# The end of a streaming encoder layer: a layer norm step of the last prompt tile put behind the samples' mean, and the samples' stores split over two queues

## Chip, cores and metric

The kernel runs on the 8 cores of one Trainium2 chip. Each core takes one prompt of 2048 frames and two sample streams of 32 frames; the cores exchange nothing. The metric is the device time of the slowest core, in microseconds. The engines of a core are TensorE (PE; its weight loads are PEld), VectorE (DVE), ScalarE (ACT), GpSimd (POOL) and SyncE (SP). Transfers are issued by an engine's queue (SPq, ACTq, POOLq) and carried out by the core's 16 DMA engines.

## The reference

One layer: a combined input projection, sliding-window attention for one half of the mixed columns and a gated linear recurrence (RG-LRU) for the other, an output projection, and a layer norm. The change touches only the last line of the layer.

```python
z = x @ w_in + b_in                       # x (B, T, 2048); split in q, k, v, gates, lru input
o_attn = _attn_prompt(q, k, v, sinks)     # or _attn_sample with the cached keys and values
h = _rglru(xc, h0, w_ga, b_ga, w_gx, b_gx, lam)
u = concat([o_attn * silu(g_attn), h * silu(g_lru)])
y = _layer_norm(DEEPNORM_ALPHA * x + u @ w_out, ln_g, ln_b)

def _layer_norm(y, g, b):
    mu = mean(y); var = mean(square(y - mu))
    return (y - mu) * rsqrt(var + LN_EPS) * g + b
```

It is computed for x_prompt (8, 2048, 2048) and x_sample (16, 32, 2048); the new key and value windows, conv inputs and hidden states are outputs too. All inputs and outputs are float32.

## The kernel before

Each engine has its own program (`prog_pe`, `prog_act`, `prog_dve`, `prog_pool`, `prog_sp`), in an order that is written out by hand, and the programs meet at semaphores (`Sig`). The kernel works in two passes p = 0 and 1 over 1024 prompt columns each; pass 1 also carries the 64 sample columns (two streams of 32). Within a pass come input projection, attention and recurrence, interleaved by the string table `HALVES`, and then the output projection with the layer norm, by tiles of 128 rows: `NTILE` is 8 in pass 0 and 9 in pass 1. Tile 8 of pass 1 (below: the samples' tile) holds the 64 sample rows twice: partitions 0 to 63 hold columns 0 to 1023 of the output, and partitions 64 to 127 columns 1024 to 2047, so its tile `yy[:, 0, 0:1024]` is 128 by 1024.

For every tile t the output projection runs in column groups of 512 (`y_part`, L680; four groups cg for a prompt tile, two for the samples' tile, in `y_samples`, L692). Then:

- VectorE evicts each group from PSUM with the residual added and its row sums (L1186), in order of cg. Directly after the eviction of cg = 0 of tile t it runs `tail(t - 1)`, the end of the layer norm of the tile before.
- VectorE sums the parts (L1193) and makes the negative mean (L1201). For the samples' tile a small matmul with the matrix `pair` adds the two halves between these two steps (L698).
- ScalarE takes the squares of the centred tile with their sum (L905), and the root of the variance (L911). For the samples' tile there is again a pair matmul (L698) between the two.
- `tail(t)` on VectorE (L1161 to L1176): the reciprocal of the root (L1164); the first affine step (L1170), (y + negative mean) * g over the whole width; the second affine step (L1175), * 1/root + b, in the parts that `store_parts` gives: one of 2048 columns for most tiles, two for the last tile of a pass (two of 512 columns for the samples' tile). Each part raises `tail_d`. `TAILS[k]` is the count of `tail_d` after tile k = 8p + t.
- SyncE stores each part when `tail_d` says so (L1345): a prompt tile with one DMA (L1347, 1 MB); the samples' tile with two DMAs of 64 partitions for each part (L1350), so four of 128 KB. At the end it waits for all stores.

`tail(8)`, the samples' own, runs last, after the loop over tiles. In pass 1 the order of VectorE around the change is so: eviction of cg = 0 of tile 8; reciprocal, first and second affine step of tile 7; eviction of cg = 1 of tile 8; sum, mean; reciprocal and affine steps of tile 8. Each engine starts its instructions in the order of its program, so a wait holds up all that stands behind it in that program. ScalarE issues no DMA anywhere in the kernel.

Of the kernel before, what the change touches and what calls it, by code (L numbers as in the profile page):

```python
# [301 lines left out]
def build():  # L302
# [136 lines left out]
    lnp_in = Sig(nc, "sample_ln_loaded")  # L439
    xr_in = [Sig(nc, "xr%d_loaded" % i) for i in range(4)]  # L440
    y_out = [Sig(nc, "y%d_stored" % i) for i in range(4)]
    k_out = Sig(nc, "k_stored")
    v_out = Sig(nc, "v_stored")
    win_out = Sig(nc, "window_stored")
# [317 lines left out]
    def prog_act(e):  # L762
# [126 lines left out]
        for p in range(2):  # L889
            for st in STEPS[p]:  # L890
                kind = st[0]
                if kind == "ev":
                    group(p, st[1], st[2])
                elif kind == "L":
                    lru(p, st[1], st[2])
                elif kind == "E":
                    exps(p, st[1])
                elif kind == "O" and PL.oev[(p, st[1])][0] == "a":
                    o_move(p, st[1])
            for t in range(NTILE[p]):  # L900
                yb, k, w = t % 4, 8 * p + t, D if t < 8 else D // 2
                e.wait_ge(mu_d.sem, 2 * (k + 1))
                if k >= 4:
                    e.wait_ge(rs_d.sem, k - 3)
                ysq_a.on(e.activation(out=junk[:, 0:w], in_=yy[:, yb, 0:w], func=AF.Square, bias=lnst[:, yb, 5:6],  # L905
                                      accum_out=lnst[:, yb, 6:7]))
                if t == 8:
                    e.wait_ge(pr_mm.sem, 2)
                else:
                    e.wait_ge(ysq_a.sem, k + 1)  # L910
                yrt_a.on(e.activation(out=lnst[:, yb, 7:8], in_=lnst[:, yb, 6:7] if t < 8 else PS[:, 3, 0:1], func=AF.Sqrt,  # L911
                                      scale=1.0 / D, bias=epsb[:]))


    def prog_dve(e):
# [212 lines left out]
        for p in range(2):  # L1128
# [30 lines left out]
                hist_d.on(e.tensor_copy(out=V[:, 0, :, :], in_=V[:, 8, :, :]))  # L1159

            def tail(t):  # L1161
                yb, k, w = t % 4, 8 * p + t, D if t < 8 else D // 2
                e.wait_ge(yrt_a.sem, k + 1)
                n = rs_d.on(e.reciprocal(out=lnst[:, yb, 7:8], in_=lnst[:, yb, 7:8]))  # L1164
                if t == 0:
                    e.wait_ge(ln_in.sem, 32 * (p + 1))
                elif t == 8:
                    e.wait_ge(lnp_in.sem, 16)
                g, bb = (lng, lnb) if t < 8 else (lnp[:, 0:w], lnp[:, w:D])
                m = tail_d.on(e.scalar_tensor_tensor(out=yy[:, yb, 0:w], in0=yy[:, yb, 0:w], scalar=lnst[:, yb, 5:6],  # L1170
                                                     in1=g[:, 0:w], op0=ALU.add, op1=ALU.mult))
                e.wait_ge(tail_d.sem, m)
                e.wait_ge(rs_d.sem, n)
                for lo, hi in store_parts(p, t):
                    tail_d.on(e.scalar_tensor_tensor(out=yy[:, yb, lo:hi], in0=yy[:, yb, lo:hi], scalar=lnst[:, yb, 7:8],  # L1175
                                                     in1=bb[:, lo:hi], op0=ALU.mult, op1=ALU.add))  # L1176

            for t in range(NTILE[p]):
# [4 lines left out]
                for cg in range(ncg):  # L1183
                    e.wait_ge(y_mm.sem, PL.ym[(p, t, cg)])
                    part = yy[:, yb, cg * 512:(cg + 1) * 512]
                    n = yev_d.on(e.scalar_tensor_tensor(out=part, in0=part, scalar=ALPHA, in1=PS[:, (t % 2) * 4 + cg, :],  # L1186
                                                        op0=ALU.mult, op1=ALU.add, accum_out=lnst[:, yb, cg:cg + 1]))
                    if cg == 0 and t >= 1:
                        tail(t - 1)
                if p == 0 and t == 7:  # L1190
                    pad(1, 0)
                e.wait_ge(yev_d.sem, n)
# [5 lines left out]
                else:  # L1198
                    e.wait_ge(mu_d.sem, n)
                    total = lnst[:, yb, 4:5]  # L1200
                mu_d.on(e.tensor_scalar(out=lnst[:, yb, 5:6], in0=total, scalar1=1.0 / D, scalar2=None, op0=ALU.mult))  # L1201
                if p == 1 and t == 3:
                    e.wait_ge(ost_tr.sem, 1)
                    e.tensor_copy(out=ost[:, 0:512], in_=PS[0:12, 2, :])
                    ost_d.on(e.tensor_copy(out=ost[:, 512:1024], in_=PS[0:12, 3, :]))
# [64 lines left out]
    def prog_sp(e):  # L1270
# [18 lines left out]
        for p in range(2):  # L1289
# [52 lines left out]
            for t in range(NTILE[p]):  # L1342
                parts = store_parts(p, t)
                for q, (lo, hi) in enumerate(parts):
                    e.wait_ge(tail_d.sem, TAILS[8 * p + t] - len(parts) + q + 1)  # L1345
                    if t < 8:
                        y_out[t % 4].on(e.dma_start(out=rows(p, t, yp, ys)[:, lo:hi], in_=yy[:, t % 4, lo:hi]), 16)  # L1347
                    else:
                        for h in range(2):
                            y_out[0].on(e.dma_start(out=ys[:, h * (D // 2) + lo:h * (D // 2) + hi],  # L1350
                                                    in_=yy[64 * h:64 * h + 64, 0, lo:hi]), 16)
                if p == 1 and t == 4:
                    e.wait_ge(ost_d.sem, 1)
                    st_out.on(e.dma_start(out=hp, in_=ost[0:1, :]), 16)
# [8 lines left out]
        e.wait_ge(win_out.sem, 16 * 4)  # L1363
        e.wait_ge(k_out.sem, 16 * 3)
        e.wait_ge(v_out.sem, 16 * 3)
        e.wait_ge(y_out[0].sem, 16 * (STORES[0] + 6))
        for s, n in zip(y_out[1:], STORES[1:]):
            e.wait_ge(s.sem, 16 * (n + 2))

# [8 lines left out]
def store_parts(p, t):  # L1378

    w = D if t < 8 else D // 2  # L1380
    return [(0, w // 2), (w // 2, w)] if t == NTILE[p] - 1 else [(0, D)]
# [125 lines left out]
```

## Time and profile before

| | us |
|---|---|
| median of the 3 runs | 911.69 |
| lowest and highest of them | 888.96 and 989.32 |
| the profiled execution | 887.74 |
| span of its slowest core (core 2), first to last instruction | 886.7 |
| span of its fastest core (core 3) | 872.9 |

All rows below are from core 2 of the profiled execution. Times are microseconds from the span's start unless marked ns. In a row of the timeline stand start, duration, engine, line, operation, what it writes and reads, shapes, a count, and in brackets the idle time before it and what ended it. An issue of a DMA is short; the time until its data has arrived is called landing. The chain of work that ended last is followed back from the last instruction; "issue" in it is time for which the profile shows no wait.

### The profile page before, as it was taken

The numbers are of one execution on the slowest core, as the hardware profiler recorded it, in microseconds if no ns is written. First come the engines' busy times: TensorE is split into PE (matmuls) and PEld (weight loads), VectorE is DVE, ScalarE is ACT, GpSimd is POOL, SyncE is SP. The second block draws the span as 40 slices with busy tenths as digits, with TensorE's granted clock in tenths as the row PEclk, the third lists the DMA queues.
The fourth block names the chain that finished last, engine by engine and source line by source line (L and its number), as shares of the span: only waits on it lengthen the run. The fifth ranks groups of instructions, "written<-read, shape, count | busy, mean of one in ns | idle before, by whom it ended". The sixth has DMA issues, their size and how long they took to land.

```text
span 886.7 us, 15092 instructions; the slowest of 8 cores (872.9 to 886.7 us)
## 1 busy us (share of the span) xinstructions
PE 828.6 (93%) x4732; PEld 433.5 (49%) x4732; DVE 572.3 (65%) x1280; ACT 487.0 (55%) x1100; POOL 73.4 (8%) x141
## 2 busy tenths in 40 slices
PE   4779976999999998999999999999999999899994
PEld 1235632444444443444466765565656565344442
DVE  2024555997988960375741639989899998058464
ACT  0055283999788850121255458989988986022211
POOL 9001000000000023000011000000000000000000
PEclk9999996999999999999999999999999999989997
DMA  9999698766766679999769416667756676976422
GB/s 125 158 193 169 109 117 75 112 93 118 116 107 92 104 116 211 252 235 203 252 134 185 73 21 99 116 110 108 115 94 101 98 106 103 215 299 232 169 89 77
DMA packets 99206, 121.93 MB, mean 138 GB/s; under 512 B 75116, under 2 KB 78700, under 8 KB 93240
## 3 DMA queue, kind: packets, MB, share of 16 engines
q0 software_dynamic: 19728, 60.33, 44.2%
q1 hardware_dynamic: 79400, 60.64, 28.3%
q8 instruction: 39, 0.64, 0.3%
q14 instruction: 39, 0.32, 0.1%
HBM read 145.71 MB, written 18.14 MB: 185 GB/s over the span
## 4 chain that ended last, share of the span: by engine, by line
PE 66%; DMA 21%; DVE 4%; issue 3%; ACT 3%; POOL 2%; DVEq 0%; SPq 0%; ACTq 0%; POOLq 0%
PE p_PS L548 45%; PE p_PS L680 10%; DMA yp<-s_yy 6%; DMA s_woA<-wouta 5%; DMA s_xT<-xt 4%; PE p_PS L561 3%; PE p_PS L670 3%; DMA s_PTs<-s_P 3%; DMA s_lnb<-lnb 2%; PE p_PS L636 2%; PE p_PS L603 1%; DVE s_yy L1170 1%; DMA s_wb<-win 1%; POOL s_w L1222 1%; POOL s_xT L1219 1%
## 5 line engine op out<-in xcount | busy, mean ns | idle before, releaser
L548 PE MATMUL p_PS<-s_xT,s_wb 128*128 128x512 bf16 (+2 forms) x2528 | 465.2, 341 | 1.2 <-DMA s_wb<-win 1.2
L548 PEld LDWEIGHTS p_PS<-s_xT,s_wb 128*128 128x128 bf16 x2528 | 243.6, 98 | 194.1 <-issue 14.0
L905 ACT ACTIVATE s_junk<-s_yy,s_lnst 128x2048 bf16<-128x2048 f32 (+1 forms) x17 | 33.2, 1952 | 204.6 <-DVE s_lnst L1201 204.6
L680 PE MATMUL p_PS<-s_woA,s_uT 128*128 128x512 bf16 x512 | 123.0, 388 | 6.7 <-DMA s_woA<-wouta 6.7
L680 PE MATMUL p_PS<-s_woB,s_uT 128*128 128x512 bf16 x512 | 118.8, 379 | 1.8 <-DVE s_yy L1186 1.8
L874 ACT ACTIVATE s_Pe<-s_ssc,s_negm 128x193 bf16<-128x193 f32 (+3 forms) x272 | 118.7, 447 | 3.1 <-DVE s_negm L1050 2.0
L1186 DVE SCALAR_TENSOR_TENSOR s_yy<-s_yy,p_PS 128x512 f32<-128x512 f32 x66 | 43.4, 684 | 85.2 <-DMA s_yy<-xp 48.8
L680 PEld LDWEIGHTS p_PS<-s_woA,s_uT 128*128 128x128 bf16 x512 | 50.8, 100 | 70.7 <-issue 13.1
L1046 DVE TENSOR_TENSOR s_ssc<-p_PS,s_bias 128x384 f32<-128x384 f32 (+3 forms) x136 | 67.0, 535 | 27.6 <-PE p_PS L636 24.4
L1215 POOL DMA_DIRECT2D s_wb<-win x62 | 33.6, 552 | 612.9 <-PE p_PS L548 612.9
L680 PEld LDWEIGHTS p_PS<-s_woB,s_uT 128*128 128x128 bf16 x512 | 49.8, 98 | 62.4 <-issue 2.7
L922 DVE SCALAR_TENSOR_TENSOR s_gbuf<-s_tA,s_gbuf 128x512 f32<-128x512 f32 (+2 forms) x40 | 23.5, 595 | 66.7 <-ACT s_gbuf L818 66.3
L1050 DVE TENSOR_REDUCE s_negm<-s_ssc 128x2 f32<-128x386 f32 (+3 forms) x136 | 66.5, 531 | 0.0
L816 ACT ACTIVATE s_tA<-p_PS,s_bth 128x512 f32<-128x512 f32 (+2 forms) x80 | 48.7, 608 | 30.1 <-PE p_PS L548 23.6
L978 DVE SCALAR_TENSOR_TENSOR s_xc<-s_xl,s_cst,s_xc 128x1024 f32<-128x1024 f32 (+1 forms) x48 | 63.1, 1315 | 1.7
L1073 DVE TENSOR_SCALAR s_P<-s_Pe,s_rinv 128x192 bf16<-128x192 bf16 (+3 forms) x272 | 53.8, 264 | 15.9 <-DMA s_PTs<-s_P 15.1
L874 ACT ACTIVATION_READ_ACCUMULATOR s_Pe<-s_ssc,s_negm 128x1 f32 x272 | 53.0, 195 | 0.0
L531 PE MATMUL p_PS<-s_xT,s_w 128*128 128x512 bf16 x128 | 31.9, 398 | 20.2 <-DMA s_xT<-xt 20.1
L670 PE MATMUL p_PS<-s_PTs,s_V 128*128 128x256 bf16 x248 | 37.1, 275 | 14.0 <-DMA s_PTs<-s_P 14.0
L809 ACT ACTIVATE s_xl<-p_PS,s_cst 128x512 f32<-128x512 f32 (+1 forms) x32 | 19.5, 622 | 47.7 <-PE p_PS L531 40.2
L1170 DVE SCALAR_TENSOR_TENSOR s_yy<-s_yy,s_lnst,s_lng 128x2048 f32<-128x2048 f32 x16 | 37.4, 2335 | 10.5 <-DMA s_lnb<-lnb 10.5
L799 ACT ACTIVATE s_QT<-p_PS,s_btq 128x512 bf16<-128x512 f32 (+2 forms) x40 | 23.8, 609 | 35.9 <-PE p_PS L548 35.8
(136 smaller groups left out, 781.7 us busy)
## 6 DMA issues: line engine op xcount, KB each, us to landing
s_wb<-win POOLq DMA_DIRECT2D x62, 512.0 KB, 6.5
s_yy<-xp SPq DMA_DIRECT2D x16, 1024.0 KB, 11.5
yp<-s_yy SPq DMA_DIRECT2D x15, 1024.0 KB, 5.0
s_woA<-wouta POOLq DMA_DIRECT2D x8, 1024.0 KB, 15.1
s_xT<-xt POOLq DMA_DIRECT2D x16, 272.0 KB, 65.7
s_xT<-xt POOLq DMA_DIRECT2D x16, 256.0 KB, 18.6
s_woB<-woutb POOLq DMA_DIRECT2D x8, 512.0 KB, 16.5
s_w<-w POOLq DMA_DIRECT2D x16, 128.0 KB, 16.5
```

Source lines behind the costliest of these rows:

```text
L548: ins = e.matmul(PS[:, b, 0:hi - lo], lhsT=wpart(p, i, k), rhs=xT[:, k, lo:hi], start=(k == 0), stop=(k == 15))
L670: ins = e.matmul(PS[:, b, 0:256].rearrange("p (a q) -> p a q", a=2), lhsT=V[:, t, j, 64 * h:64 * h + 128], rhs=PTs[:, u % RT, 4 * h + half ...
L680: ins = e.matmul(PS[:, b, :], lhsT=uT[:, k, t * 128:t * 128 + 128], rhs=rhs, start=(k == 8), stop=(k == 7))
L816: t_a.on(e.activation(out=tA[s % 2][:, 0:hi - lo], in_=src, func=AF.Tanh, bias=bih, scale=0.5))
L874: ins = e.activation(out=Pe[:, u % 2, w, 0:nk + 1], in_=ssc[:, u % 2, w, ko_:ko_ + nk + 1], func=AF.Exp, bias=negm[:, u % 2, w:w + 1], acc ...
L978: cv_d.on(e.scalar_tensor_tensor(out=xc[:, 0:w], in0=xl[:, i:i + w], scalar=cw[:, c, i:i + 1], in1=xc[:, 0:w], op0=ALU.mult, op1=ALU.add))
L1046: sb_d.on(e.tensor_tensor(out=ssc[:, u % 2, 2 * h:2 * h + 2, ko_:ko_ + nk], in0=src[:, :, 0:nk], in1=bias[:, 4 * j + 2 * h:4 * j + 2 * h + ...
L1050: mx_d.on(e.tensor_reduce(out=negm[:, u % 2, 2 * h:2 * h + 2], in_=ssc[:, u % 2, 2 * h:2 * h + 2, ko_:ko_ + nk + 1], axis=AX.X, op=ALU.max ...
L1073: ins = e.tensor_scalar(out=P[:, u % 2, w, at:at + nk], in0=Pe[:, u % 2, w, 0:nk], scalar1=rinv[:, u % 2, w:w + 1], scalar2=1.0, op0=ALU.m ...
L1170: m = tail_d.on(e.scalar_tensor_tensor(out=yy[:, yb, 0:w], in0=yy[:, yb, 0:w], scalar=lnst[:, yb, 5:6], in1=g[:, 0:w], op0=ALU.add, op1=AL ...
L1186: n = yev_d.on(e.scalar_tensor_tensor(out=part, in0=part, scalar=ALPHA, in1=PS[:, (t % 2) * 4 + cg, :], op0=ALU.mult, op1=ALU.add, accum_o ...
L1215: w_in_s[PL.slot[(p, i)]].on(e.dma_start(out=wtile(p, i), in_=win[i]), 16)
```

## The change

Two edits. (1) `tail(t)` is cut in two: `centred(t)` (reciprocal and first affine step) and `shifted(t)` (second affine step). For all tiles but one they run back to back as before. For the last prompt tile (t - 1 = 7 of pass 1) only `centred(7)` stands behind the eviction of cg = 0 of the samples' tile; `shifted(7)` stands behind the samples' mean. (2) Of the four stores of the samples' tile, SyncE issues the two of partitions 0 to 63, and ScalarE, after its last root, the two of partitions 64 to 127, each with its own wait for `tail_d`. They have a semaphore of their own, `ys_out`, for which SyncE waits at the end.

```diff
--- before.py
+++ after.py
@@ -439,6 +439,7 @@
     lnp_in = Sig(nc, "sample_ln_loaded")
     xr_in = [Sig(nc, "xr%d_loaded" % i) for i in range(4)]
     y_out = [Sig(nc, "y%d_stored" % i) for i in range(4)]
+    ys_out = Sig(nc, "sample_columns_stored")
     k_out = Sig(nc, "k_stored")
     v_out = Sig(nc, "v_stored")
     win_out = Sig(nc, "window_stored")
@@ -910,6 +911,9 @@
                     e.wait_ge(ysq_a.sem, k + 1)
                 yrt_a.on(e.activation(out=lnst[:, yb, 7:8], in_=lnst[:, yb, 6:7] if t < 8 else PS[:, 3, 0:1], func=AF.Sqrt,
                                       scale=1.0 / D, bias=epsb[:]))
+        for q, (lo, hi) in enumerate(store_parts(1, 8)):
+            e.wait_ge(tail_d.sem, TAILS[16] - len(store_parts(1, 8)) + q + 1)
+            ys_out.on(e.dma_start(out=ys[:, D // 2 + lo:D // 2 + hi], in_=yy[64:128, 0, lo:hi]), 16)
 
 
     def prog_dve(e):
@@ -1159,18 +1163,26 @@
                 hist_d.on(e.tensor_copy(out=V[:, 0, :, :], in_=V[:, 8, :, :]))
 
             def tail(t):
+                centred(t)
+                shifted(t)
+
+            def centred(t):
                 yb, k, w = t % 4, 8 * p + t, D if t < 8 else D // 2
                 e.wait_ge(yrt_a.sem, k + 1)
-                n = rs_d.on(e.reciprocal(out=lnst[:, yb, 7:8], in_=lnst[:, yb, 7:8]))
+                rs_d.on(e.reciprocal(out=lnst[:, yb, 7:8], in_=lnst[:, yb, 7:8]))
                 if t == 0:
                     e.wait_ge(ln_in.sem, 32 * (p + 1))
                 elif t == 8:
                     e.wait_ge(lnp_in.sem, 16)
-                g, bb = (lng, lnb) if t < 8 else (lnp[:, 0:w], lnp[:, w:D])
-                m = tail_d.on(e.scalar_tensor_tensor(out=yy[:, yb, 0:w], in0=yy[:, yb, 0:w], scalar=lnst[:, yb, 5:6],
+                g = lng if t < 8 else lnp[:, 0:w]
+                tail_d.on(e.scalar_tensor_tensor(out=yy[:, yb, 0:w], in0=yy[:, yb, 0:w], scalar=lnst[:, yb, 5:6],
                                                      in1=g[:, 0:w], op0=ALU.add, op1=ALU.mult))
-                e.wait_ge(tail_d.sem, m)
-                e.wait_ge(rs_d.sem, n)
+
+            def shifted(t):
+                yb, k, w = t % 4, 8 * p + t, D if t < 8 else D // 2
+                bb = lnb if t < 8 else lnp[:, w:D]
+                e.wait_ge(tail_d.sem, TAILS[k] - len(store_parts(p, t)))
+                e.wait_ge(rs_d.sem, k + 1)
                 for lo, hi in store_parts(p, t):
                     tail_d.on(e.scalar_tensor_tensor(out=yy[:, yb, lo:hi], in0=yy[:, yb, lo:hi], scalar=lnst[:, yb, 7:8],
                                                      in1=bb[:, lo:hi], op0=ALU.mult, op1=ALU.add))
@@ -1186,7 +1198,10 @@
                     n = yev_d.on(e.scalar_tensor_tensor(out=part, in0=part, scalar=ALPHA, in1=PS[:, (t % 2) * 4 + cg, :],
                                                         op0=ALU.mult, op1=ALU.add, accum_out=lnst[:, yb, cg:cg + 1]))
                     if cg == 0 and t >= 1:
-                        tail(t - 1)
+                        if t < 8:
+                            tail(t - 1)
+                        else:
+                            centred(t - 1)
                 if p == 0 and t == 7:
                     pad(1, 0)
                 e.wait_ge(yev_d.sem, n)
@@ -1199,6 +1214,8 @@
                     e.wait_ge(mu_d.sem, n)
                     total = lnst[:, yb, 4:5]
                 mu_d.on(e.tensor_scalar(out=lnst[:, yb, 5:6], in0=total, scalar1=1.0 / D, scalar2=None, op0=ALU.mult))
+                if t == 8:
+                    shifted(t - 1)
                 if p == 1 and t == 3:
                     e.wait_ge(ost_tr.sem, 1)
                     e.tensor_copy(out=ost[:, 0:512], in_=PS[0:12, 2, :])
@@ -1346,9 +1363,7 @@
                     if t < 8:
                         y_out[t % 4].on(e.dma_start(out=rows(p, t, yp, ys)[:, lo:hi], in_=yy[:, t % 4, lo:hi]), 16)
                     else:
-                        for h in range(2):
-                            y_out[0].on(e.dma_start(out=ys[:, h * (D // 2) + lo:h * (D // 2) + hi],
-                                                    in_=yy[64 * h:64 * h + 64, 0, lo:hi]), 16)
+                        y_out[0].on(e.dma_start(out=ys[:, lo:hi], in_=yy[0:64, 0, lo:hi]), 16)
                 if p == 1 and t == 4:
                     e.wait_ge(ost_d.sem, 1)
                     st_out.on(e.dma_start(out=hp, in_=ost[0:1, :]), 16)
@@ -1363,7 +1378,8 @@
         e.wait_ge(win_out.sem, 16 * 4)
         e.wait_ge(k_out.sem, 16 * 3)
         e.wait_ge(v_out.sem, 16 * 3)
-        e.wait_ge(y_out[0].sem, 16 * (STORES[0] + 6))
+        e.wait_ge(y_out[0].sem, 16 * (STORES[0] + 4))
+        e.wait_ge(ys_out.sem, 16 * 2)
         for s, n in zip(y_out[1:], STORES[1:]):
             e.wait_ge(s.sem, 16 * (n + 2))
```

## Rows read from the trace of the kernel before

**Rows 1.** Head of the page; then core 6 in the list of cores.
```profile
span 886.7 us, 15092 instructions; the slowest of 8 cores (872.9 to 886.7 us)
...
PE 828.6 (93%) x4732; PEld 433.5 (49%) x4732; DVE 572.3 (65%) x1280; ACT 487.0 (55%) x1100; POOL 73.4 (8%) x141
...
core 6: 884.5 us, clock 0.983
```

**Rows 2.** Chain of work that ended last, 800 to 888: start us, us, what.
```profile
873.24 2.06 issue
```

**Rows 3.** Timeline, VectorE, 830 to 888: start us, us, engine, line, operation.
```profile
870.52 2.33 DVE L1170 SCALAR_TENSOR_TENSOR s_yy<-s_yy,s_lnst,s_lng 128x2048 f32<-128x2048 f32 x1
873.03 2.35 DVE L1175 SCALAR_TENSOR_TENSOR s_yy<-s_yy,s_lnst,s_lnb 128x2048 f32<-128x2048 f32 x1 [0.18 <-DVE s_yy L1170]
875.30 0.68 DVE L1186 SCALAR_TENSOR_TENSOR s_yy<-s_yy,p_PS 128x512 f32<-128x512 f32 x1
...
876.86 0.16 DVE L1201 TENSOR_SCALAR s_lnst<-p_PS 128x1 f32<-128x1 f32 x1 [0.61 <-PE p_PS L698]
879.57 0.16 DVE L1164 RECIPROCAL s_lnst<-s_lnst 128x1 f32<-128x1 f32 x1 [2.55 <-ACT s_lnst L911]
...
881.13 1.42 DVE L1175 SCALAR_TENSOR_TENSOR s_yy<-s_yy,s_lnst,s_lnp 128x512 f32<-128x512 f32 x2 [0.17 <-DVE s_yy L1170]
```

**Rows 4.** Timeline, TensorE and VectorE around the samples' matmuls, same columns.
```profile
867.83 1.89 PE L692 MATMUL p_PS<-s_woA,s_uT 128*64 128x512 bf16 x16
...
869.83 0.69 DVE L1186 SCALAR_TENSOR_TENSOR s_yy<-s_yy,p_PS 128x512 f32<-128x512 f32 x1 [2.36 <-PE p_PS L692]
...
871.28 1.89 PE L692 MATMUL p_PS<-s_woA,s_uT 128*64 128x512 bf16 x16
...
876.40 0.35 PE L698 MATMUL p_PS<-s_lnst,s_pair 128*128 128x1 f32 x2 [3.22 <-DVE s_lnst L1193]
...
878.55 0.56 PE L698 MATMUL p_PS<-s_lnst,s_pair 128*128 128x1 f32 x2 [1.80 <-ACT s_junk L905]
```

**Rows 5.** SyncE's queue; issue (ns) and landing (us) of L1347; x3 from 840; L1350.
```profile
875.46 0.33 SPq L1347 DMA_DIRECT2D yp<-s_yy  x1
...
881.95 2.43 SPq L1350 DMA_DIRECT2D ys<-s_yy  x4
...
L1347 SPq DMA_DIRECT2D yp<-s_yy x17: 332/344/1768, 375.4 to 875.5; - x17
...
DMA to landing us min/median/max: 3.9/5.2/16.9
...
yp<-s_yy SPq DMA_DIRECT2D x3, 1024.0 KB, 3.9
...
DMA to landing us min/median/max: 2.3/2.4/2.4
```

**Rows 6.** Stretches: busy us of PE, PEld, DVE, ACT, POOL; clock; DMA share; GB/s.
```profile
876.00:877.00 1.00, 0.35 (x2) 0.30 (x2) 0.30 (x2) 0.00 (x0) 0.00 (x0) 1.00 0.85 360
...
877.00:878.00 1.00, 0.00 (x0) 0.00 (x0) 0.02 (x1) 0.83 (x1) 0.00 (x0) 0.56 1.01 418
...
883.00:884.00 1.00, 0.00 (x0) 0.00 (x0) 0.00 (x0) 0.00 (x0) 0.00 (x0) 0.50 0.81 188
...
884.00:885.00 1.00, 0.00 (x0) 0.00 (x0) 0.00 (x0) 0.00 (x0) 0.00 (x0) 0.50 0.87 199
...
885.00:886.00 1.00, 0.00 (x0) 0.00 (x0) 0.00 (x0) 0.00 (x0) 0.00 (x0) 0.50 0.59 137
```

**Rows 7.** DMA traffic, 875 to 887, GB/s in 40 slots of 0.3 us.
```profile
GB/s 0 0 0 0 437 437 437 437 437 410 410 437 55 0 0 0 0 0 0 0 0 0 0 0 0 0 0 198 212 219 205 219 171 191 212 123 0 0 0 0
```

**Rows 8.** DMA traffic and queues, 370 to 385: packets, MB, share of 16 engines.
```profile
DMA packets 984, 3.89 MB, mean 260 GB/s; under 512 B 117, under 2 KB 117, under 8 KB 652
...
q0 software_dynamic: 603, 1.16, 51.9%
q1 hardware_dynamic: 380, 2.71, 51.6%
```

## The prediction

> **What bounds the kernel now.** I began with the head of the page and the list of cores [rows 1]: TensorE is busy for 93% of the span, and the eight cores do the same work in 872.9 to 886.7 us. The reader should see two things: a few microseconds on one core are less than what separates one core from the next, and the body is TensorE's. Neither part of the change touches that body. `tail` is used for every tile, but with t < 8 the new code calls `centred` and `shifted` back to back, with the same waits. So only the stretch after the last prompt tile's matmuls can move, and I read the chain of work that ended last there [rows 2], then the timeline around it [rows 3, 4], the queue of SyncE [rows 5], and the DMA traffic [rows 6, 7].
>
> In the chain, TensorE ends its last large matmuls at 871.28 + 1.89 = 873.17 [rows 4]. From there on the path is VectorE: tile 7's affine (L1170, then L1175 at 873.03, 2.35 us), and only after it the eviction of the samples' second half (L1186 at 875.30). The chain shows the time in between as 2.06 us of "issue" [rows 2]: that is VectorE busy with L1175 while the data of the eviction lay ready. After the eviction comes a serial string of small steps over VectorE, TensorE and ScalarE: mean, squares, root, reciprocal (L1164 at 879.57), the samples' affine (L1170, then two L1175 from 881.13), the four stores (from 881.95), and the landing of the last.
>
> **Part 1, the second affine step of tile 7 moves behind the samples' mean.** The eviction for cg=0 started 0.11 us after TensorE's modelled end (867.83 + 1.89 = 869.72, start 869.83) [rows 4]. The same for cg=1 gives 873.17 + 0.11 = 873.28. VectorE is free by then: L1170 of tile 7 started at 870.52 and takes 2.33, so it ends at 872.85 [rows 3]. The eviction moves from 875.30 to 873.28: **2.02 us earlier**.
>
> Everything behind it up to the mean has the same steps: eviction 873.28, first pair matmul 876.40 - 2.02 = 874.38, mean (L1201) 876.86 - 2.02 = 874.84 [rows 3]. Now VectorE takes the moved step. It starts about 0.17 us after the mean did (the cost of two waits and a start, as at L1175 behind L1170: 0.18 idle [rows 3]), at 875.01, and ends at 877.36. What covers it is VectorE's wait for the root: 2.55 us idle before L1164 in the trace [rows 3], against a step of 2.35. ScalarE's squares, the second pair matmul and the root, moved by 2.02, let the reciprocal start at 877.55. So the cover holds by 0.2 us. If it failed, only the excess would go onto the path; without any cover the step would cost its 2.35 again.
>
> One small extra: the granted clock was 1.00 in 876 to 877, 0.56 in 877 to 878 and 0.50 at the end [rows 6], that is, it fell from 2.4 to 1.2 GHz at about 877.1, after TensorE had had nothing but the first pair matmul since 873.17. The second pair matmul took 0.56 us at the lower level, the first 0.35 at the upper [rows 4]. It will now run at 876.53, ahead of that time, and may save 0.21. But VectorE is busy until 877.36 less an overlap of 0.08 (L1175 at 873.03 with 2.35, next start 875.30 [rows 3]), so the reciprocal can't come before 877.3. I bound this by 0 and 0.2 and take 0.1: part 1 gives **2.1 us**.
>
> What the moved step makes late: tile 7's 1 MB store. It was issued at 875.46 [rows 5], now at 877.48. Its data flowed from 876.2 to 878.65 (slots of 0.3 us) [rows 7], so now from 878.2 to 880.7. In SyncE's queue it stands ahead of the samples' stores, whose first issue moves from 881.95 to about 879.85; its data began 1.15 us after the issue (slot at 883.1 [rows 7]), so now at about 881.0. The two transfers still miss each other by some 0.3 us. The 3.9 us from issue to landing that the last three of these took [rows 5] makes the big store land at 881.4, before the last small one. Nothing but the final waits needs it.
>
> **Part 2, half of the samples' stores on ScalarE's queue.** Before, SyncE issues four stores of 128 KB in 2.43 us, one per 0.61 [rows 5]. The last starts at 881.95 + 3 x 0.61 = 883.78 and lands 2.4 us later, at 886.2. Four issues become two pairs side by side. The second pair waits for the second L1175, which ends at 882.55 (881.13 + 1.42 [rows 3]), moved to 880.45: the last issue now starts at about 880.5 instead of 881.7 (883.78 less 2.1). By issue times alone that would be 1.2 us more. It doesn't follow, because the DMA engines were nearly full: their busy share was 0.81, 0.87 and 0.59 in the three microseconds from 883 [rows 6], a sum of 2.27 us, while the data took 883.1 to 885.7, 2.6 us. A packet is 2 KB (four stores of 64 rows make 256, 16 per engine, 2.27 / 16 = 0.142 us each); the same engines move tile 7's 8 KB packets at 437 GB/s against some 205 here [rows 7]. If packets keep their time, the stores can't take less than 2.27 us, and part 2 saves at most 2.6 - 2.27 = 0.33 us. That is my value: **0.3 us**; the lower bound is 0.
>
> What stands behind the new waits: ScalarE has nothing after its root of the samples' tile, so its two waits for `tail_d` hold up nobody. SyncE's final waits gain one for `ys_out`, and before it they wait for the same landing anyway.
>
> The Trainium skill weighs against part 2 on two pages. "DMA: Bandwidth & Descriptors", section "Issuing engines are not separate DMA queues", says that transfers issued by different engines run on the same 16 DMA engines and that only sequencer time is saved; by that rule the saving is the 0 to 0.3 above, and the busy shares agree. "Perfetto Trace Analysis", section "DMA Instruction — HWDGE (DVE, Sync)", says that an issue locks the descriptor generator for exclusive use; were it one for both queues, part 2 would give 0 (rival B). No row here can show that, as only SyncE issues on this path.
>
> **Sum.** Part 1 2.1 and part 2 0.3: 2.4 us off. The profiled execution took 887.74 us, of which 886.7 are the span of its slowest core, the core read here. All cores run the same tail, so the slowest keeps its place: 887.74 - 2.4 = **885.3 us**. The runs shown are 888.96, 911.69 and 989.32; the profiled one is 1.2 under the lowest and 24 under their median. The forecast is for an execution like the profiled one.
>
> **Rivals.**
> A (forecast): the path moves by the VectorE step, packets pace the stores; 2.2 to 2.7 off, 885.0 to 885.5.
> B: the two queues issue in turn, one store per 0.61 as before. For it: before, the data kept exactly the pace of the issues (128 KB per 0.61 us is 214 GB/s, the slots show 198 to 219 [rows 7]). Part 2 gives nothing; 1.8 to 2.1 off, 885.8.
> C: two queues let an engine overlap one packet's fixed time with another's. For it: in the stretch 370 to 385, the only kind here with two queues, their packet times add up to 103.5% of the engines [rows 8], so packets of two queues do overlap; against it, the mean rate there was 260 GB/s, far from 437 [rows 7], and overlapping packets may each just last longer. Fixed part from the two sizes: 8 KB takes 2.45 us / 8 = 0.306, 2 KB 0.142, so 0.027 per KB and 0.087 fixed. Then only the last issue counts: 880.5 + 1.15, and half of the data at 437 GB/s (0.6) ends at 882.3 instead of 885.7: 3.4 off at most; 2.8 to 3.4, 884.6.
> D (the other side): ScalarE's queue has carried no transfer before this point, and its first one is slow. Nearest rows: the slowest issue of a prompt tile's store took 1.77 us against 0.34, 1.4 more, and the slowest landing 16.9 against 3.9, 13 more [rows 5]. It decides from 2.4 us on. At 1.4 more the kernel is still 1.0 faster (886.7); at 13 more it is 898.3, slower than before. Against it: the last three stores of prompt tiles land in 3.9 [rows 5]; here the engines are idle but for the stores.
>
> **How the numbers follow.** A 0.45, B 0.2, C 0.2, D 0.1 (of which half ends slower than before), something else 0.05. None reaches 2% (18 us), about what a measurement of this kernel can tell from no change, so "within 2%" follows from every case: 0.96, and 0.02 on each side for scatter. The range must hold the scatter too, which is larger than the effect. Low end: C's 884.3, less 1.2 (profiled against lowest run), less 2.2 (the gap from the slowest core to the next [rows 1]): 881. High end: it takes in D's 898.3 and, as two of the three runs shown lie above 911, the shown median without any saving: 912. The forecast's own range is 884.5 to 886.
>
> **What would show it.** Part 1: the chain goes from the last L692 matmul straight to L1186, and the "issue" piece of 2 us is gone; the moved step lies between mean and reciprocal, with the idle time before the reciprocal under 0.3 us instead of 2.55. From the end of the last large matmul (873.17) to the reciprocal (879.57) it takes 4.3 us instead of 6.4. Clock: the second pair matmul takes 0.35. Part 2: four issues on two engines within 1.2 us; data of the samples' stores in 2.3 us, at about 230 GB/s (A), in 2.6 (B), or under 2 (C). D shows as a longer time from ScalarE's issues to landing. From the last large matmul to the end of the core's span it took 886.7 - 873.17 = 13.5 us; I expect 11.1. This difference judges the prediction better than the total does. It would be wrong if the reciprocal came later than 4.5 us after the matmuls, or if the tail were longer than 11.5.

## The result

| | kernel before | changed kernel |
|---|---|---|
| median of the runs (21 each), us | 886.87 | 882.77 |
| profiled execution, us | 887.74 | 884.02 |
| span of its slowest core | 886.7 | 882.9 |
| last large matmul to reciprocal (L1164, now L1172), median of 8 cores | 6.40 | 4.30 |
| first store of the samples to the end of the span, median of 8 cores | 4.72 | 4.22 |
| last large matmul to the end of the span ("tail"), median of 8 cores | 13.52 | 10.86 |

The ratio of the times is 0.9964 (95% interval 0.9949 to 0.9978), or 2.0 to 4.5 us off 887; the forecast was 2.4 off. The median shown ahead of the prediction, 911.69, rested on three runs; 21 give 886.87. Some executions run half of the cores at a lower clock and are some per cent longer: the ratios leave them out, and where a whole series below was of that kind no ratio is given, only the tail, which the traces give core by core.

The profile after is of core 4, in the head of its page:

```profile
span 882.9 us, 15095 instructions; the slowest of 8 cores (863.4 to 882.9 us)
...
PE 824.8 (93%) x4732; PEld 432.2 (49%) x4732; DVE 572.4 (65%) x1280; ACT 486.9 (55%) x1100; POOL 73.4 (8%) x141
```

The chain of work that ended last. The 2.06 us of "issue" in [rows 2] are gone; from the samples' matmuls it goes to the eviction with steps of 0.02 to 0.04:

```profile
865.08 7.05 PE p_PS L693 x64
872.12 0.03 issue
872.15 0.02 DVEq L1196
872.17 0.04 issue
872.22 0.71 DVE s_yy L1198 x2
```

The timeline of VectorE and TensorE, which answers to [rows 3, 4]. The lines are numbered anew: L1187 is the second affine step, L1198 the eviction, L1172 the reciprocal.

```profile
870.21 1.89 PE L693 MATMUL p_PS<-s_woA,s_uT 128*64 128x512 bf16 x16
872.22 0.69 DVE L1198 SCALAR_TENSOR_TENSOR s_yy<-s_yy,p_PS 128x512 f32<-128x512 f32 x1 [0.43 <-PE p_PS L693]
...
873.78 0.16 DVE L1216 TENSOR_SCALAR s_lnst<-p_PS 128x1 f32<-128x1 f32 x1 [0.61 <-PE p_PS L699]
873.97 2.35 DVE L1187 SCALAR_TENSOR_TENSOR s_yy<-s_yy,s_lnst,s_lnb 128x2048 f32<-128x2048 f32 x1
...
875.48 0.35 PE L699 MATMUL p_PS<-s_lnst,s_pair 128*128 128x1 f32 x2 [1.80 <-ACT s_junk L906]
...
876.29 0.16 DVE L1172 RECIPROCAL s_lnst<-s_lnst 128x1 f32<-128x1 f32 x1
...
877.86 1.42 DVE L1187 SCALAR_TENSOR_TENSOR s_yy<-s_yy,s_lnst,s_lnp 128x512 f32<-128x512 f32 x2 [0.17 <-DVE s_yy L1178]
```

The large matmuls end at 872.10; the eviction starts 0.12 later, the moved step 0.19 after the mean, and VectorE waits for nothing before the reciprocal, where 2.55 us were idle before. The two queues, and the DMA traffic from 879.4 to 882.6 in slots of 0.08 us, which answer to [rows 5, 7]:

```profile
878.68 1.16 SPq L1366 DMA_DIRECT2D ys<-s_yy  x2
878.69 1.42 ACTq L916 DMA_DIRECT2D ys<-s_yy  x2
```
```profile
GB/s 717 819 102 0 0 77 205 205 256 128 256 128 205 205 231 384 410 384 359 410 410 384 307 180 307 307 256 205 77 128 77 77 0 0 0 0 0 0 0 0
```

The issues stand side by side. The data of the four stores takes some 2.1 us instead of 2.6: 0.7 to 0.8 us at about 200 GB/s, as before, then 0.56 us at 359 to 410, which no slot of the small stores showed before, and 0.8 us that fall off from 307.

The packets of the two queues (q1 is SyncE's, q10 ScalarE's) hardly run side by side, though the issues do. The rows below are of core 4, first 879.8 to 880.4, then 880.96 to 881.16; they hold packets, MB and the share of 16 engines:

```profile
q1 hardware_dynamic: 59, 0.10, 81.9%
...
DMA packets 47, 0.08 MB, mean 410 GB/s; under 512 B 7, under 2 KB 7, under 8 KB 47
...
q1 hardware_dynamic: 40, 0.08, 104.5%
q10 hardware_dynamic: 7, 0.00, 4.3%
```

In the first stretch only SyncE's first store flows; the first packet of ScalarE's starts at 880.46, 0.60 us behind SyncE's first. In the second stretch the data is that of SyncE's second store alone, which reads partitions 0 to 63 like its first: 40 packets take 104.5% of 16 engines for 0.2 us, 0.084 us each instead of 0.142. The packets of the first store take 0.155 on average, those of the three others 0.086 to 0.095.

### The profile page after: what moved, and what is told of

The parts are those of the page before. It is cut to its first block, busy times and chain, and to the rows that moved or that the text cites. A ratio compares the mean times of both kernels' runs of the same rounds, so it can differ in the third digit from the quotient of the medians.

```text
span 882.9 us, 15095 instructions; the slowest of 8 cores (863.4 to 882.9 us)
## 1 busy us (share of the span) xinstructions
PE 824.8 (93%) x4732; PEld 432.2 (49%) x4732; DVE 572.4 (65%) x1280; ACT 486.9 (55%) x1100; POOL 73.4 (8%) x141
## 4 chain that ended last, share of the span: by engine, by line
PE 67%; DMA 21%; DVE 4%; ACT 3%; issue 2%; POOL 2%; DVEq 0%; SPq 0%; ACTq 0%; POOLq 0%
PE p_PS L549 46%; PE p_PS L681 10%; DMA yp<-s_yy 6%; DMA s_woA<-wouta 5%; DMA s_xT<-xt 3%; PE p_PS L562 3%; PE p_PS L671 3%; DMA s_PTs<-s_P 3%; DMA s_lnb<-lnb 2%; PE p_PS L637 2%; PE p_PS L604 1%; DMA s_wb<-win 1%; DVE s_yy L1178 1%; POOL s_w L1239 1%; POOL s_xT L1236 1%
## 5 line engine op out<-in xcount | busy, mean ns | idle before, releaser
L681 PE MATMUL p_PS<-s_woA,s_uT 128*128 128x512 bf16 x512 | 120.7, 383 | 6.2 <-DMA s_woA<-wouta 6.2
L1198 DVE SCALAR_TENSOR_TENSOR s_yy<-s_yy,p_PS 128x512 f32<-128x512 f32 x66 | 43.4, 684 | 88.4 <-PE p_PS L681 49.7
```

Of the source, the lines that this page charges most:

```text
L681: ins = e.matmul(PS[:, b, :], lhsT=uT[:, k, t * 128:t * 128 + 128], rhs=rhs, start=(k == 8), stop=(k == 7))
```

## The experiments

"Tail" is always the stretch from the modelled end of the last large matmul to the end of the core's span. Times without a core are medians of eight cores.

**1. Each part alone.** The first keeps the moved step and gives all four stores back to SyncE (the L1350 of before); the second keeps the split stores and takes the move back (its edit is shown, with the lines between left out):

```diff
-                        if t < 8:
-                            tail(t - 1)
-                        else:
-                            centred(t - 1)
+                        tail(t - 1)
...
-                if t == 8:
-                    shifted(t - 1)
```

> Only the second affine step of the last prompt tile is moved; all four stores of the samples stay with SyncE. Measured per core from the modelled end of the last large matmul (TensorE, 128x512): before, the reciprocal of the samples' tile came 6.40 or 6.61 us later and the span ended 13.49 to 13.68 us later; with both parts 4.19 or 4.39 and 10.78 to 11.29. Theory (the parts add up): reciprocal at 4.2 to 4.4, from the first store to the end 4.7 as before, tail 11.3 to 11.6; time 2.0 to 2.3 us under before, ratio 0.9975. Rival (the stores got faster because the 1 MB store of the prompt tile now comes right before them, or for another reason that lies in part 1): first store to end about 4.2 here too, tail 10.8 to 11.0.

> Only the stores are split over SyncE's and ScalarE's queue; the affine step stays in front of the eviction. Theory (the parts add up): reciprocal at 6.4 or 6.6 us after the last large matmul, from the first store to the end 4.2 instead of 4.7, tail 13.0 to 13.1; time 0.5 us under before, ratio 0.9994, not to be told from 1. Packets of two queues overlap on the DMA engines: rate above 300 GB/s in some slot between 0.3 and 0.4 us long. Rival (the descriptors are made one issue after the other for both queues): first store to end 4.7, tail 13.5, rate not above 220 GB/s.

Part 1 alone: reciprocal at 4.18 to 4.40, first store to end 4.75, tail 11.43. Part 2 alone: 6.41, 4.17, tail 12.98. Against before (13.52) that is 2.09 and 0.54, together 2.63; both parts gave 2.66. Cores 4 to 7 alone give 2.00 and 0.54, and 2.69 for both parts. The parts add up to within 0.16, and both rivals fall. The total times can't part versions that lie so close. DMA traffic of core 4, first of part 1 alone (878 to 885), then of part 2 alone (868 to 875), in slots of 0.175 us:

```profile
GB/s 0 0 0 609 140 702 234 562 328 421 515 234 655 94 702 140 655 0 117 222 199 187 223 211 199 223 234 187 187 176 222 187 187 35 0 0 0 0 0 0
```
```profile
GB/s 0 0 0 0 0 0 0 0 0 0 0 0 0 0 0 0 47 211 222 129 211 398 386 398 281 304 293 82 35 0 0 0 0 0 0 0 0 47 0 0
```

In the first the 1 MB store goes at 430 on average and the small ones at 200 throughout; in the second only the first small one does.

**2. Is ScalarE's queue slower?** Part 1, with all four stores issued by ScalarE:

```diff
-            ys_out.on(e.dma_start(out=ys[:, D // 2 + lo:D // 2 + hi], in_=yy[64:128, 0, lo:hi]), 16)
+            for h in range(2):
+                ys_out.on(e.dma_start(out=ys[:, h * (D // 2) + lo:h * (D // 2) + hi],
+                                      in_=yy[64 * h:64 * h + 64, 0, lo:hi]), 16)
```

> Part 1, with all four stores of the samples issued by ScalarE, which has issued no transfer before. With both parts its stores took 2.9 to 3.0 us from issue to landing, SyncE's 2.4 to 2.5. Theory (the longer landing comes from sharing the DMA engines with the other queue): 2.3 to 2.4 here, issues 0.6 apart, first store to end 4.7, tail 11.3 to 11.6, as with part 1 alone. Rival D of the prediction (ScalarE's queue is itself slower, or its first transfer is): landing 2.9 or more, first store to end 5.2 or more, tail 11.9 or more.

Landing 2.4 us on five cores and 2.6 to 2.8 on three, first store to end 4.56, tail 11.30. The queue is as good as SyncE's (2.4; 4.75; 11.43), its first transfer too: rival D falls. The 2.9 to 3.1 us of ScalarE's stores with both parts thus belong to the two queues together: its first packet starts 0.6 us behind SyncE's (core 4), and its second issue takes 0.75 us on four cores and 0.64 on the other four, beside SyncE's 0.50.

**3. How much cover has the moved step?** Behind it a second one of the same size:

```diff
                 if t == 8:
                     shifted(t - 1)
+                    e.scalar_tensor_tensor(out=lng[:], in0=lng[:], scalar=lnst[:, 3, 7:8], in1=lnb[:], op0=ALU.mult, op1=ALU.add)
```

> Both parts, and behind the moved step a second one of the same size (on the row of lng, which nobody reads any more), so that 4.7 us stand in the place of 2.35. Theory (VectorE's wait for the root covers the step but for about 0.2 us and no more): reciprocal 4.19 + 2.27 = 6.4 to 6.5 us after the last large matmul on every core, whether the second pair matmul is fast or slow; tail 13.0 to 13.2 (before: 13.5). Rival (there is more cover than that, or VectorE's step slows ScalarE's squares beside it): reciprocal under 6.2, or the squares longer than 1.15 us.

```profile
871.35 2.35 DVE L1187 SCALAR_TENSOR_TENSOR s_yy<-s_yy,s_lnst,s_lnb 128x2048 f32<-128x2048 f32 x1
873.62 2.35 DVE L1219 SCALAR_TENSOR_TENSOR s_lng<-s_lng,s_lnst,s_lnb 128x2048 f32<-128x2048 f32 x1
875.88 0.16 DVE L1172 RECIPROCAL s_lnst<-s_lnst 128x1 f32<-128x1 f32 x1
```

Reciprocal at 6.39 or 6.40 on all eight cores, 2.20 later than the cores of both parts with the short pair matmul (4.19) for a step that spaces its successor by 2.27: 0.07 us of cover were left there, and 0.27 on those with the long one (4.39). ScalarE's squares beside it kept their 1.15 us. Tail 12.96: nearly the whole second step lies on the path.

**4. The step in a place without a wait.** It stands behind the eviction, ahead of the sum and the mean:

```diff
+                if t == 8:
+                    shifted(t - 1)
                 if p == 0 and t == 7:
                     pad(1, 0)
```

> Both parts, but the moved step stands directly behind the eviction of the samples' second half, before its sum and the mean, where VectorE has no wait to fill. Theory (the gain of part 1 is only the cover by the wait for the root): the eviction comes early (0.12 us after the matmuls), but everything behind it 2.2 to 2.3 us later: reciprocal at 6.4 to 6.7, tail 12.9 to 13.2, as with part 2 alone. Rival (the gain comes from evicting early, so that TensorE or ScalarE get on): reciprocal under 6.0.

```profile
871.39 0.69 DVE L1198 SCALAR_TENSOR_TENSOR s_yy<-s_yy,p_PS 128x512 f32<-128x512 f32 x1 [0.43 <-PE p_PS L693]
872.01 0.08 DVE L1198 DVE_READ_ACCUMULATOR s_yy<-s_yy,p_PS 128x1 f32 x1
872.01 2.35 DVE L1187 SCALAR_TENSOR_TENSOR s_yy<-s_yy,s_lnst,s_lnb 128x2048 f32<-128x2048 f32 x1
...
877.74 0.16 DVE L1172 RECIPROCAL s_lnst<-s_lnst 128x1 f32<-128x1 f32 x1 [2.55 <-ACT s_lnst L912]
```

Reciprocal at 6.45 to 6.67, tail 13.09. The eviction is early and nothing is won: the wait of 2.55 us is back in front of the reciprocal. The gain of part 1 is the filled wait.

**5. The clock.** Of the 16 cores in two profiles of the changed kernel, the second pair matmul takes 0.56 us on nine, 0.35 on six and 0.37 on one. The experiment gives TensorE work in its idle time:

```diff
+            bank_wait(7)
             for q, (sem, val) in enumerate(((mu_d, 2 * 16 + 1), (ysq_a, 17))):
+                for _ in range(4 if q == 0 else 6):
+                    e.matmul(PS[:, 7, :], lhsT=uT[:, 0, 0:128], rhs=woB[:, 0, 0:512], start=True, stop=True)
```

> Both parts, plus matmuls whose result nobody reads: 4 of 512 columns behind the samples' last large one and 6 between the two pair matmuls, in TensorE's idle time. With both parts alone the second pair matmul took 0.56 us on four cores and 0.35 on four, the granted clock having fallen from 2.4 to 1.2 GHz around it. Theory (the time of the fall decides between the two lengths): 0.35 on all eight cores, reciprocal 4.19 us after the last large matmul on all, none at 4.39, tail 10.8 to 10.9. Rival (the two lengths come from something else, such as the time at which ScalarE's result is seen): still both lengths.

In the changed kernel the granted clock falls from 2.4 to 1.2 GHz at the end of TensorE's work, but not at the same distance: core 4 (first row) has a mean of 0.89 in 875 to 876, so it fell at 875.8, behind the pair matmul of 875.48; core 1 (second row) 0.59 in 868 to 869, so at 868.2, ahead of its pair matmul of 868.90. That is 3.7 and 2.7 us after the last large matmul; core 4 had done both pair matmuls before the fall, core 1 only the first. Over the eight cores the distance is 2.1 (core 5) to 4.1 us (core 7).

```profile
875.00:876.00 1.00, 0.35 (x2) 0.30 (x2) 1.00 (x1) 0.40 (x3) 0.00 (x0) 0.89 0.00 0
```
```profile
868.00:869.00 1.00, 0.10 (x1) 0.13 (x1) 1.00 (x1) 0.76 (x2) 0.00 (x0) 0.59 0.00 0
```

With the spare matmuls (timeline of core 5) it is 0.35 on all eight cores, and the reciprocal at 4.18 or 4.19:

```profile
882.57 1.04 PE L699 MATMUL p_PS<-s_woB,s_uT 128*128 128x512 bf16 x4
883.85 0.35 PE L702 MATMUL p_PS<-s_lnst,s_pair 128*128 128x1 f32 x2 [0.24 <-DVE s_lnst L1211]
884.07 1.46 PE L699 MATMUL p_PS<-s_woB,s_uT 128*128 128x512 bf16 x6
886.01 0.35 PE L702 MATMUL p_PS<-s_lnst,s_pair 128*128 128x1 f32 x2 [0.49 <-ACT s_junk L909]
```

Tail 10.76 (10.69 to 11.49), 0.1 less than both parts. The clock made the two lengths.

**6. What paces the stores?** After experiment 1 my theory was that the first packets only wait for their descriptors. Two ways to give the descriptors time: the 1 MB store held back until it stands right in front of the small ones, all on SyncE, and rows of 4 KB instead of 2 KB, on one queue and on two.

```diff
-                    e.wait_ge(tail_d.sem, TAILS[8 * p + t] - len(parts) + q + 1)
+                    e.wait_ge(tail_d.sem, TAILS[16] if (p, t) == (1, 7) else TAILS[8 * p + t] - len(parts) + q + 1)
```

> Part 1 with all four stores of the samples on SyncE's queue, and the 1 MB store of the last prompt tile held back until the samples' tile is done, so that it is issued right in front of them. Its data takes some 2.5 us, in which the four small stores are issued (0.61 apart) and queue up behind it. Theory (a packet of 2 KB doesn't need 0.14 us of a DMA engine: the first packets only wait for their descriptors, one issue per 0.6 us; where descriptors are ready it takes 0.08 to 0.09): the four stores' data flows at 350 to 400 GB/s behind the big store, in 1.3 to 1.5 us; tail 12.8 to 13.0. Rival (the prediction's step: a packet of 2 KB takes 0.142 us of its engine in one queue): 230 GB/s, 2.3 us, tail 13.6 to 13.9.

```diff
-    return [(0, w // 2), (w // 2, w)] if t == NTILE[p] - 1 else [(0, D)]
+    return [(0, w // 2), (w // 2, w)] if (p, t) == (0, 7) else [(0, w)]
```

> Part 1, the samples' last affine step in one piece of 1024 columns and two stores of 64 rows by 4 KB instead of four by 2 KB, both on SyncE's queue. The first issue comes some 0.5 us later than with halves, at 7.1 to 7.3 us after the last large matmul. Theory (the supply of descriptors sets the pace, 64 packets per 0.6 us): 4 KB packets flow at about 400 GB/s, 1.3 us, first store to end 3.4, tail 10.5 to 10.7: less than part 1 alone (11.2 to 11.6) and no more than both parts (10.8 to 11.3), with one queue. Rival (fixed time per packet and queue, 0.196 us for 4 KB): 330 GB/s, 1.6 us, tail 10.9 to 11.1.

> As before, but the second of the two stores of 4 KB rows goes to ScalarE's queue. Theory (descriptors ready ahead let the data flow at the full rate; one queue's supply is already enough for 4 KB packets): rate about 400 GB/s, first store to end 3.2 to 3.4, tail within 0.2 us of the one with one queue. Rival (two queues always help, as they overlap packets): 0.4 us or more below it.

The tails were 13.80, 11.09 and 11.16. The first two lie in the rivals' ranges; only the last comparison (one queue against two, within 0.2) came out as my theory had it. The traffic shows why: behind the big store (core 4, 885 to 892, slots of 0.175), then one queue with rows of 4 KB (core 4, 894 to 898.5, slots of 0.11):

```profile
GB/s 0 0 0 0 0 0 749 94 655 328 421 515 234 702 47 749 94 655 328 421 59 223 222 176 199 386 410 386 223 234 258 164 59 0 0 0 0 0 0 0
```
```profile
GB/s 146 874 218 291 655 218 510 510 146 0 0 0 0 0 0 400 146 109 364 182 109 328 109 73 400 109 0 401 291 218 437 546 146 291 0 0 0 0 0 0
```

In the first, the data of the first small store (partitions 0 to 63) starts 2.96 us after its issue instead of 1.15, so its descriptors had 1.8 us of lead, and it still flows at 200. Then come three slots at 386 to 410. They hold 0.207 MB, and a store has 0.131: the second store (64 to 127) and more than half of the third, which reads partitions 0 to 63 again. The rest goes at 220 to 260. In the second, packets are twice as large and the first store still flows at some 210 on average, the second at about 330. For the first store neither the lead of its descriptors nor the packet size sets the 200.

Two queues change nothing in this order. With rows of 4 KB on two queues (core 4) the issues start 0.01 us apart, but from 876.6 to 878.0 only SyncE's packets flow, and ScalarE's first one starts at 878.05, 1.35 us behind SyncE's first, as the second store does on one queue (1.36):

```profile
q1 hardware_dynamic: 64, 0.26, 92.9%
```

So every store that flows at 200 reads 64 partitions, but not every store of 64 partitions flows at 200: where a later one stands ready while the one ahead of it flows, it reaches up to 410, from either half.

**7. All 128 partitions.** Together with part 1 and the spare matmuls of experiment 5, the output of the samples is laid out as 128 rows of 1024, so that one store can read all partitions:

```diff
-    yp = dout("yp", [SEQ, D]); ys = dout("ys", [2 * NS, D])
+    yp = dout("yp", [SEQ, D]); ys = dout("ys", [4 * NS, D // 2])
...
-                        y_out[0].on(e.dma_start(out=ys[:, lo:hi], in_=yy[0:64, 0, lo:hi]), 16)
+                        y_out[0].on(e.dma_start(out=ys[:, lo:hi], in_=yy[:, 0, lo:hi]), 16)
```

> Part 1 with the clock kept by the spare matmuls, and the samples' stores reshaped: two instead of four, each from all 128 partitions with rows of 2 KB (512 columns), both on SyncE's queue, into an output laid out as 128 rows of 1024 (the host only puts the rows back in order). Every store of the samples so far read 64 partitions. Their first one flowed at about 200 GB/s with rows of 2 KB and with rows of 4 KB, on one queue and on two, and at the start of the backlog behind the big store; the prompt tiles' stores of 128 partitions flow at 400 to 437. Theory (a transfer that reads 64 partitions reaches half of what one from 128 does, whatever its packets): 2 KB packets from 128 partitions flow at 350 to 440 GB/s on one queue, the data of each store takes 0.6 to 0.75 us, first store to end 3.0 to 3.3, tail 9.6 to 9.9, against 10.7 to 10.9 with the kept clock and four stores on two queues; time 3.8 us under before, ratio 0.9957. Rival (packets of 2 KB cost 0.142 us each in one queue): 230 GB/s, first store to end 4.0 or more, tail 10.6 or more.

Core 6, 873 to 881, slots of 0.2 us; then its issues:

```profile
GB/s 0 41 0 0 0 0 0 0 0 0 0 0 0 0 0 0 0 655 410 246 655 287 369 614 164 532 451 205 655 72 400 410 389 389 369 399 195 0 0 0
...
ys<-s_yy SPq DMA_DIRECT2D x2, 256.0 KB, 2.2
```

Packets of 2 KB, one queue, 370 to 410 GB/s from the first slot on. First store to end 3.25, tail 9.83 (9.71 to 10.79), which is 0.9 under the kept clock with four stores on two queues (10.76) and 3.7 under before. It is the shortest tail found, with SyncE alone, the move and the kept clock; that the whole kernel is shorter by as much is not shown.

The step changes more than the partitions: a store has 128 packets instead of 64, its issue takes 0.33 us instead of 0.50 to 0.60, there are two stores instead of four, and the rows of the output lie 4 KB apart instead of 8. Experiment 8 excludes the last; the number of packets and the issue are not told apart from the partitions by any run.

**8. The first affine step of the samples ahead of the root.** It needs only the mean:

```diff
                 if t == 8:
-                    shifted(t - 1)
+                    e.wait_ge(lnp_in.sem, 16)
+                    e.wait_ge(y_out[1].sem, 16 * (STORES[1] + 2))
+                    e.wait_ge(mu_d.sem, 2 * 17)
+                    tail_d.on(e.scalar_tensor_tensor(out=yy[:, 1, 0:D // 2], in0=yy[:, 0, 0:D // 2], scalar=lnst[:, 0, 5:6],
+                                                     in1=lnp[:, 0:D // 2], op0=ALU.add, op1=ALU.mult))
...
+                    half7(0)
```

Here `half7(0)` is the moved step on columns 0 to 1535; `half7(1)`, on the rest, follows the samples' second affine steps.

> Both parts, and VectorE's steps reordered once more: behind the samples' mean it takes the first affine step of the samples' tile (it needs only the mean; it writes to the free buffer yy[:, 1]), then 1536 of the 2048 columns of the moved step; behind the root's reciprocal at once the two second affine steps of the samples, and last the other 512 columns of the prompt tile, with a store of their own. Theory (the serial string from the last matmul to the last landing is what counts, and it holds 1.28 us of VectorE that don't need the root): reciprocal later, at 4.9 to 5.1, first store at 6.0 to 6.2, but the end earlier: tail 10.2 to 10.5, 0.4 to 0.7 below both parts. Rival (the last piece of the prompt tile, issued at 7.4, and its landing become the end, or the stores in flight disturb each other): tail 10.8 or more.

Reciprocal at 4.88, first store at 5.97, both at the low end of what was expected; but first store to end 5.17 and tail 11.13, 0.2 to 0.3 longer than both parts. The small stores now run into the data of the prompt tile's larger piece: landing 3.3 to 3.9 us instead of 2.4 to 3.3. And they no longer end the kernel: the last piece of the prompt tile is issued 7.4 us after the large matmuls and lands 3.6 to 3.8 later (4.8 on core 6), which is the tail. Both halves of the rival hold. The ratio is 0.9953 (0.9933 to 0.9973). The changed kernel itself was timed once more on the same chip:

> The changed kernel itself, on the same chip as the two below. Expected as first measured: reciprocal 4.19 or 4.39 us after the last large matmul, tail 10.8 to 11.3, ratio to the kernel before 0.9964 within its interval.

Its ratio is 0.9971 (0.9951 to 0.9990), its tail 10.94. The intervals overlap widely, and ratios can't rank tails that differ by 0.2 us. The traces can.

That last piece reads 128 partitions in rows of 2 KB and writes rows that lie 8 KB apart, as those of the small stores do. On core 4, in 879.4 to 880.0, where only its data flows:

```profile
DMA packets 124, 0.23 MB, mean 386 GB/s; under 512 B 11, under 2 KB 11, under 8 KB 124
```

So the distance of the rows in the output did not hold the small stores at 200.

## Why the prediction held, and where a term was off

**Part 1, the move (2.02 us).** Right. The eviction came 0.12 us after the matmuls (0.11 in the sum), the moved step 0.19 after the mean (0.17). Experiments 3 and 4 show that the filled wait is the gain, and that the cover is 0.07 to 0.27 us (0.2 in the prediction).

**The clock (0.1 us, between 0 and 0.2).** Right as a bound and in the mean, not as a step: I let the fall stay where it had been, 3.9 us after the large matmuls (877.1 in [rows 6]), and so expected the short pair matmul on every core. It falls between 2.1 and 4.1, so about half the cores get 0.2 and the others nothing. The trace of before held this already: its falls come 2.5 (core 3: granted clock 0.85 in 861 to 862, large matmuls done at 859.22) to 4.2 us (core 0) after the large matmuls, and on cores 3 and 7 the first pair matmul took 0.56 too. The prediction read core 2 alone.

**The big store.** Right: issued at 876.39, 2.29 ahead of the first small one, and its data (4.29 + 0.74 to about 7.5 us after the matmuls) ends before that of the small ones begins. Of the margin of 0.3 us some 0.16 were left on core 4: two empty slots of 0.08 us in the traffic shown above.

**Part 2 (0.3 us, bounds 0 and 0.33).** The term that was mis-sized. It measured 0.54 alone and 0.50 in the table. The failed step is "if packets keep their time, the stores can't take less than 2.27 us". They took some 2.1, because the packets did not keep it. Before, a store was issued every 0.61 us and its data took about as long, so each store flowed by itself at 200. With two issues side by side later stores stand ready, and their packets take 0.084 to 0.102 us instead of 0.142 (means of a store, all eight cores); the same happens on one queue behind a backlog (experiment 6). Those of the first store still take 0.155 to 0.169. The 0.142 us was thus no property of a 2 KB packet, and a high busy share [rows 6] only says that packets were open: it is 0.87 at 199 GB/s and 1.09 at 410. With 128 partitions, packets of 2 KB take 0.084 us from the first on (experiment 7).

The Trainium skill has a rule that I didn't weigh: "SBUF — State Buffer", section "Door 1: The DMA port swizzle (why `[64,N]` ≈ `[32,N]`)", says that partitions 0 to 63 reach only 8 of the 16 ports that DMA uses, half of the full rate. The first stores agree, 200 to 220 here against 400 to 437 with 128 partitions; SyncE's second store, also from partitions 0 to 63, flowed at 410 for 0.2 us, and for it the measurement decides. The same page of the Trainium skill, section "Can I just issue two DMAs to hit both halves?", finds that two such transfers serialize, only 6% faster at once. The order agrees, as ScalarE's data starts only when SyncE's is nearly through; but 512 KB in 2.1 instead of 2.6 us is some 25% more, so the measurement decides for a larger gain. Why a first store of 64 partitions flows at 200 and a later one at up to 410 isn't settled. That later data is read ahead, while the store before it is being written, would fit; no run shows it.

**Rival B** (issues in turn, nothing gained) falls by its size: the gain was 0.54 us. Two issues start 0.01 us apart and take 0.51 and 0.55 us each, so the issues themselves don't wait for each other. Its mechanism is not excluded for the data, which does come in turn: ScalarE's first packet starts 0.6 us behind SyncE's with rows of 2 KB and 1.35 with rows of 4 KB. **Rival C** named the right effect, slots far above 231 GB/s, with the wrong mechanism and size: packets get just as short on one queue with a backlog, its "fixed part" of 0.087 us per packet is what a whole packet of 2 KB takes there (0.086 to 0.088 in the second and third store, core 4), and rows of 4 KB, which it puts at 330 GB/s, went at 200 in the first store. **Rival D** falls with experiment 2.

**The sum.** Tail 10.86 against the 11.1 expected and 13.52 before: 2.66 off where 2.4 stood. The median of 882.77 lies 2.5 below the 885.3, because the sum started from a single execution, 0.9 above the median that 21 runs gave later, and because of the 0.26 of the tail. The rest, 1.3, I put down to scatter: the tail's 2.66 lies within the interval of 2.0 to 4.5.

## To carry to other kernels

Where an engine sits idle inside a serial string, look for work of known length in front of that string which nobody downstream needs soon: what counts is the wait that it fills (2.55 us here for a step of 2.35), and the same step started 1.1 us earlier, in a place without a wait, gains nothing. Before splitting a store over queues, count the partitions it reads: two stores of 128 partitions on one queue beat four of 64 on two by 0.9 us of tail. Where stores of 64 partitions can't be avoided, have the later ones ready early: only the first flowed at 200 then. Effects of a few tenths at the end of a kernel are read from the traces of all cores, measured from a fixed event, not from the total.

## What was not expected of the hardware

- The first store from 64 partitions flowed at about 200 GB/s with rows of 2 KB and of 4 KB, with and without a backlog; stores from 128 partitions at 370 to 437.
- A later store from 64 partitions, ready while the one ahead of it flowed, reached 330 to 410 GB/s, on one queue (experiment 6) as on two, from partitions 0 to 63 (core 4 of the changed kernel, 880.96 to 881.16) as from 64 to 127.
- The data of two stores issued 0.01 us apart on two queues flowed one behind the other: 0.60 us apart with rows of 2 KB, 1.35 with rows of 4 KB (core 4).
- The fall of the granted clock came 2.1 to 4.2 us after the last large matmul, differently on each core, so that one small matmul differs by 0.2 us from core to core.
- ScalarE's second issue beside SyncE's took 0.75 us on four cores and 0.64 on four, SyncE's 0.50; alone, ScalarE's four issues took 2.49 us in all (core 4), SyncE's 2.43. An issue of 128 rows of 2 KB took 0.33 us (experiment 7), one of 64 rows 0.51 to 0.60 (kernel before).
